# Modulation rows multiplied in attention, the next layer's h built in PSUM, squares added on GpSimd

## What was changed

1. Modulation rows are multiplied during attention. `MOD_AT` now lies between steps 8 and 45, sums and turns at 20 to 23, 33 to 36 and 52 to 55. Row buffers and partial sums lie in `xy` tiles 0 to 3, which the mixers fill only later. SP issues the load of row n + 2 one step behind the product of row n. Layer 1 takes the middle eight steps (23 to 31).
2. The next h goes through PSUM: `make_scaled` reads the norm from the bank where TensorE spread it and writes into banks 3, 4, 6 (5, 7 for chunk 2). ScalarE's copies of the norm go.
3. In the second stretch, of both layers, the squares of st 17 to 22 are added by GpSimd, behind the low half of the weights of the next step. The last one stays with VectorE.
4. All low halves of h and y are made by VectorE. ScalarE's shifted copies go.
5. Spreading at st 17 stands ahead of the eighth tile, not the fifth.

```diff
-        mod_rows = (slots[:, 8, 0:D_MODEL], slots[:, 9, 0:D_MODEL])
-        mod_part = (slots[:, 5, 0:D_MODEL], slots[:, 7, 0:D_MODEL])
...
-        MOD_AT = [62 + r for r in range(KT)] + [72 + r for r in range(KT)] + [84 + r for r in range(KT)]
-        SUM_AT = {70: (0, 0), 71: (0, 1), 80: (1, 0), 81: (1, 1), 92: (2, 0), 93: (2, 1)}
+        mod_rows = (xy[:, 0, 0:D_MODEL], xy[:, 1, 0:D_MODEL])
+        mod_part = (xy[:, 2, 0:D_MODEL], xy[:, 3, 0:D_MODEL])
...
+        MOD_AT = [8, 10, 11, 13, 14, 16, 17, 18] + [23, 24, 25, 26, 28, 29, 30, 31] + [37, 38, 39, 40, 41, 42, 44, 45]
+        SUM_AT = {20: (0, 0), 22: (0, 1), 33: (1, 0), 35: (1, 1), 52: (2, 0), 54: (2, 1)}
...
-        MAKE_AT = {17: (0, 2), 18: (2, 5), 19: (5, 8), 20: (8, 11), 21: (11, 14), 22: (14, 16)}
+        MAKE_AT = {17: (0, 3), 18: (3, 6), 19: (6, 9), 20: (9, 12), 21: (12, 15), 22: (15, 16)}
         SPREAD = (5, 7, 6)
+        SCALED = ((3, 4, 6), (5, 7))
+        def rstd_at(layer, c):
+            return rstd_all[:, cols_of(c)] if layer == 0 else psum[:, SPREAD[c], 0:CH]
+        def scaled_at(layer, c, k):
+            if layer == 0:
+                return slots[:, 3 + k, cols_of(c)]
+            banks = SCALED[c == 2]
+            return psum[:, banks[(KT * c + k) % len(banks)], 0:CH]
...
-                at = mod_at(layer, g + 1)
-                if at is not None and g + 1 not in MOD_AT[:2]:
-                    load_mod(at)
+                at = mod_at(layer, g - 1)
+                if at is not None and at + 2 < 3 * KT + KT * layer:
+                    load_mod(at + 2)
...
-                if OUT_0 - 3 <= g < OUT_0:
-                    c = g - (OUT_0 - 3)
-                    for at in POOL_Y:
...
+                if 17 < g - OUT_0 < len(OUT_STEPS):
+                    st = g - OUT_0 - 1
+                    pool.wait_ge(s.x_sq, st + 1)
+                    pool.wait_ge(s.sq_added, squares_in(st) - 1)
+                    nc.gpsimd.tensor_tensor(squares[:, cols_of(2)], squares[:, cols_of(2)], square[:, cols_of(2)],
+                                            ALU.add).then_inc(s.sq_added, 1)
...
+                if to > 0 and KT * c + k >= banks:
+                    dve.wait_ge(signals[to].h_lo_ready, KT * c + k - banks + 1)
                 for cols, cnd in pieces(c):
-                    last = nc.vector.scalar_tensor_tensor(slots[:, 3 + k, cols], xy[:, k, cols],
-                                                          mods[:, to, KT + k, cnd:cnd + 1], rstd_all[:, cols],
+                    at = part_of(c, cols)
+                    last = nc.vector.scalar_tensor_tensor(scaled_at(to, c, k)[:, at], xy[:, k, cols],
+                                                          mods[:, to, KT + k, cnd:cnd + 1], rstd_at(to, c)[:, at],
                                                           ALU.mult, ALU.mult)
...
-                if st not in (0, 16):
+                if 0 < st < 16:
                     add_squares(st - 1)
```

More of the change, by code:

```diff
@@ L575, in build, with part_of @@
         N_SPLIT = 2 * KT
-        MAKE_AT = {17: (0, 2), 18: (2, 5), 19: (5, 8), 20: (8, 11), 21: (11, 14), 22: (14, 16)}
+        MAKE_AT = {17: (0, 3), 18: (3, 6), 19: (6, 9), 20: (9, 12), 21: (12, 15), 22: (15, 16)}
         SPREAD = (5, 7, 6)
-        def pool_low(layer, k):
-            return layer == 0 and k % 2 == 1
-        def low_count(layer, c, k):
-            return sum(pool_low(layer, j) == pool_low(layer, k) for j in range(KT)) * c + sum(
-                pool_low(layer, j) == pool_low(layer, k) for j in range(k + 1))
+        SCALED = ((3, 4, 6), (5, 7))
[6 more added lines that the diff above has]
+            return psum[:, banks[(KT * c + k) % len(banks)], 0:CH]
+        def part_of(c, cols):
+            return slice(cols.start - c * CH, cols.stop - c * CH)
         def squares_in(st):
@@ L657, in sync_layer @@
                     sp.dma_start(vD(0)[:, V_CACHE], cdv[layer, :, 0, :]).then_inc(s.cache0_in, 16)
+                    if layer > 0:
+                        sp.wait_ge(signals[layer - 1].x_saved, 16 * 2 * KT)
+                    for at in range(2):
+                        load_mod(3 * KT * layer + at)
                 if g == 17:
@@ L702, in sync_layer @@
                     load_rope(layer + 1)
-                at = mod_at(layer, g + 1)
-                if at is not None:
-                    load_mod(at)
                 if c > 0:
@@ L991, in scalar_layer @@
                 if layer < LAST:
-                    if st == 17:
-                        for b in range(2):
-                            copy_rstd(s.rstd_copied, s.rstd_ready, 3 * (b + 1), b, SPREAD[b])
+                    if st == len(OUT_STEPS) - 1:
+                        high_half(act, layer + 1, 1)
                     for at in range(*MAKE_AT[st]) if st in MAKE_AT else ():
@@ L1304, in mods_at @@
                     settle()
-                    tell(nc.vector.tensor_copy(mod_row[:, cnd * 256:(cnd + 1) * 256],
-                                               psum[:, BANK_O, P:P + 256]), s.mod_copied)
+                    for f in range(2):
+                        last = nc.vector.tensor_copy(mod_row[f], psum[:, BANK_O, (f + 1) * P:(f + 2) * P])
+                    tell(last, s.mod_copied)
                 if turn_mod_at(layer, g):
@@ L1540, in add_squares @@
                 dve.wait_ge(s.x_sq, st + 1)
-                settle()
-                tell(nc.vector.tensor_tensor(squares[:, cols], squares[:, cols], square[:, cols], ALU.add), s.sq_added)
+                dve.wait_ge(s.sq_added, squares_in(st) - 1)
+                nc.vector.tensor_tensor(squares[:, cols], squares[:, cols], square[:, cols], ALU.add
+                                        ).then_inc(s.sq_added, 1)
             for st, (f, c) in enumerate(OUT_STEPS):
```

110 lines of the change are left out of this document (36 added, 74 removed).

## The program it belongs to

```python
mod = silu(cond) @ w_mod + b_mod
shift, scale, gate = split(mod, 3)
h = rmsnorm(x, g) * (1 + scale) + shift
parts = split(h @ w_in, 15)
# A: 128 x 128 position mixing; B: gated convolution of width 3
# C: windowed attention with rope; D: neighbourhood attention on the grid
y = concat(A, B, C, D)              # each with its own silu gate
x = x + gate * (y @ w_out)
...
out = rmsnorm(x, final_g)           # after two layers
```

## Where the time went without the edit

| what | us |
|---|---|
| median of 3 runs | 1297.11 (1295.48 to 1299.42) |
| the profiled execution, own time | 1296.8 |
| its span | 1295.0 |
| TensorE busy | 1198.0 |
| VectorE busy | 661.5 |
| ScalarE busy | 446.3 |
| GpSimd busy | 396.6 |

### One profiled run, no edit

The page is one execution under the profiler, slowest core; times in us unless marked ns, Lnnn a source line. Parts: engine busy times, 40 slices in busy tenths (PEclk is TensorE's granted clock), DMA queues, the critical chain, the costliest instruction groups (busy, mean ns, idle before and its releaser), DMA issues.

```text
span 1295.0 us, 20351 instructions
## 1 busy us (share of the span) xinstructions
PE 1198.0 (93%) x8010; PEld 1112.9 (86%) x8010; DVE 661.5 (51%) x1393; ACT 446.3 (34%) x1022; POOL 396.6 (31%) x314
## 2 busy tenths in 40 slices
PE   2789999999999979896987999999999999799995
PEld 0589999889889979795987999998898999799995
DVE  3754544342435667676487254433424456516457
ACT  3453444453441111231244235544534411014221
POOL 0443410243411122342341424014424112226342
PEclk9899999999999989897898999999999999899998
DMA  8411100121111244254342111001202013322324
GB/s 344 173 39 33 58 26 29 50 71 47 55 44 34 98 146 162 70 203 130 123 140 75 56 34 60 20 33 62 72 30 70 30 37 130 114 74 86 113 92 159
DMA packets 42863, 110.82 MB, mean 86 GB/s; under 512 B 6032, under 2 KB 21520, under 8 KB 41488
## 3 DMA queue, kind: packets, MB, share of 16 engines
q1 hardware_dynamic: 38736, 105.58, 24.0%
q10 hardware_dynamic: 4032, 3.93, 0.9%
HBM read 99.27 MB, written 10.22 MB: 85 GB/s over the span
## 4 chain that ended last, share of the span: by engine, by line
PE 48%; DVE 6%; DMA 1%; POOL 1%; ACT 1%; issue 1%; SPq 0%; DVEq 0%; ACTq 0%
PE psum L1009 39%; PE psum L1023 3%; PE psum L1045 3%; PE psum L1033 2%; DMA slots<-in_w_mod 1%; DVE prob L1542 1%; DVE slots L1294 1%; POOL w_lo L306 1%; DVE slots L1255 1%; DVE h_lo L1483 1%; DVE xy L1554 1%; PE psum L1053 1%; PE psum L190 0%; PE psum L1152 0%; PE psum L1071 0%
## 5 line engine op out<-in xcount | busy, mean ns | idle before, releaser
L1009 PE MATMUL psum<-h_hi,w_hi 128*128 128x384 f32 x1728 | 602.6, 349 | 16.9 <-POOL w_lo L306 5.4
L1009 PE MATMUL psum<-h_hi,w_lo 128*128 128x384 f32 x1728 | 584.4, 338 | 0.0
L1009 PE MATMUL psum<-h_lo,w_hi 128*128 128x384 f32 x1728 | 584.3, 338 | 0.0
L306 POOL TENSOR_TENSOR w_lo<-w_raw,w_hi 128x512 fp32r<-128x512 f32 x144 | 208.4, 1469 | 618.7 <-ACT w_hi L300 618.7
L1009 PEld LDWEIGHTS psum<-h_hi,w_hi 128*128 128x128 f32 x1728 | 329.2, 191 | 46.2 <-issue 36.2
L1009 PEld LDWEIGHTS psum<-h_lo,w_hi 128*128 128x128 f32 x1728 | 329.9, 191 | 0.0
L1009 PEld LDWEIGHTS psum<-h_hi,w_lo 128*128 128x128 f32 x1728 | 329.1, 190 | 0.0
L300 ACT CAST w_hi<-w_raw 128x512 fp32r<-128x512 f32 x144 | 81.8, 617 | 194.2 <-PE psum L1009 168.5
L891 ACT ACTIVATE prob<-prob,stat 128x512 f32<-128x512 f32 (+2 forms) x144 | 96.8, 673 | 108.9 <-DVE stat L1452 108.3
L1452 DVE CUSTOM_DVE_ANT_0 prob<-psum,table 128x512 f32<-128x512 f32 (+1 forms) x72 | 43.7, 644 | 104.8 <-PE psum L1023 104.8
L1294 DVE SCALAR_TENSOR_TENSOR slots<-slots,silu 128x1024 f32<-128x1024 f32 x56 | 83.4, 1529 | 25.1 <-DMA slots<-in_w_mod 23.1
(11 more groups left out here) (105 smaller groups left out, 1057.7 us busy)
## 6 DMA issues: line engine op xcount, KB each, us to landing
w_raw<-in_w_tiles SPq DMA_DIRECT2D x72, 512.0 KB, 3.3
slots<-in_w_mod SPq DMA_DIRECT2D x32, 512.0 KB, 4.6
table<-in_rpb SPq DMA_DIRECT2D x48, 192.0 KB, 2.5
slots<-in_w_mod SPq DMA_DIRECT2D x8, 1024.0 KB, 6.9
table<-in_w_tiles SPq DMA_DIRECT2D x16, 512.0 KB, 3.6
xy<-in_xT SPq DMA_DIRECT2D x8, 576.0 KB, 7.5
slots<-in_xT SPq DMA_DIRECT2D x8, 384.0 KB, 5.8
x_kept<-xy SPq DMA_DIRECT2D x8, 384.0 KB, 5.4
```

What stands on the lines that cost most here:

```text
L306: nc.gpsimd.tensor_tensor(w_lo[:, w % 2, a:b], RAW[raw_at(w)][:, a:b], w_hi[:, w % 2, a:b], ALU.subtract).then_inc(s.lo_ready, 1)
L1009: last = nc.tensor.matmul(psum[:, bank, 0:CH], a[:, w % 2, k, :], h[:, k, cols], start=(k == order[0] and a is w_hi and h is h_hi), stop=( ...
```

## Forecast, written ahead of the run

TensorE, with work for 93% of the span, was taken to bound the kernel, so only its waits could give time back. 1296.8 - 40.4 - 1.9 - 4.4 + 1.0 + 2.7 = 1253.8, forecast 1254 us, range 1239 to 1268.

## Timing with the edit

The kernel now needs 4.0% less time.

The changed kernel takes **1243.66 us** (median of 4 runs, 1243.19 to 1245.92) against 1296.30 for the kernel before in the same comparison (1292.71 to 1299.42): a ratio of 0.9596, 95% interval 0.9579 to 0.9613. The forecast was 1254, the range 1239 to 1268. The profiled execution took 1243.19 us with a span of 1241.2, 53.8 less than the span before; the working predicted 43.0 less. So 10.8 us have to be found, and they need not lie in one place.

What follows compares the result with a forecast made beforehand.

Steps and rivals of the forecast that it cites:

- Rows into attention: Modulation rows moved from steps 62 to 95 into attention: -40.4 us if attention takes the 32 products for nothing.
- the sums and turns that moved along: The 8 sums and 8 turns stay TensorE's work and move with the rows: 6.9 + 3.2 = 10.1 us.
- VectorE's 42%: VectorE's busy share in attention, 134.7 of 321.08 us, given as reason for taking the full 40.4 us gain.
- attention pays: Rival: in attention each of 32 rows costs half a microsecond, +16 us, 1270 in all; chance 0.13.
- First low halves: Start of layer 0: low halves of the first h on VectorE alone, -1.9 us (0 to -3).
- Steps 100 and 101: The waits before the first token sums at step 100 keep their chain: 0 us.
- Last steps of layer 0: Next h through PSUM, squares on GpSimd: -4.4 us up to layer 1's third step, +1.0 for the clock.
- The ring: Last steps: ScalarE's cast, GpSimd's splitting and addition, ScalarE's square and high halves follow in turn, 7.2 us against 4.16 needed.
- The +1.0 for the clock: Last steps of layer 0: three waits of 3 us may bring on the lower clock, 0 to 2.5 us, +1.0 taken.
- a clock that stays low after each wait: Rival: steps at 1.2 GHz last up to 8.3 us, four add up to 4.4 us, 1258; chance 0.09.
- Layer 1's last steps: Squares on GpSimd in layer 1: 5.75 us a turn against 4.16, +2.7 us (0 to +6).
- the ring does not bind: Rival: GpSimd's addition fits in gaps; layer 0 gains 14 instead of 3.4, layer 1 loses nothing, 1241; chance 0.12.

Runs made afterwards that it cites:

- e4: The kernel before with only the modulation rows moved into attention (buffers, loads, sums and turns with them): 1256.61 us, ratio 0.9691.
- e10: The changed kernel with one more product a row in attention (factor 0, second condition only): 1260.40 us.
- e5: The kernel before with only the low halves of the first h all on VectorE: 1293.30 us, ratio 0.9977.
- e2: The changed kernel with VectorE's wait for its own writes put back ahead of each addition of a square: 1249.20 us.
- e3: The kernel before, VectorE waiting ahead of an addition of a square only for the addition before it, not all its own writes: 1290.65 us, ratio 0.9952.
- e11: The changed kernel with the last steps' squares on VectorE again, and its wait for own writes put back ahead of each addition: 1243.05 us.
- e7: The changed kernel with each row's two products in attention followed by the same two again (factor 0): 1285.28 us.
- e1: The changed kernel with GpSimd's addition of the square of the step before moved ahead of the splitting of the weight tile: 1231.87 us, ratio 0.9495.
- e6: The changed kernel with the squares of the last steps added on VectorE again, h still through PSUM: 1230.28 us, ratio 0.9487.
- e8: The changed kernel with GpSimd's addition ahead of the splitting, and step 100's token sums before the last block, not the fifth: 1230.88 us, ratio 0.9490.
- e9: The changed kernel with the last steps' squares on VectorE again, and the scaled part of the next h kept in SBUF: 1238.12 us.

## Review

### Why the prediction held, and where its steps were off

- **Rows into attention, -40.4.** Right: -41.9 in the profile, -42.0 by e4. Steps 62 to 95 are at the floor and attention took the products for nothing; only the sums and turns that moved along cost 8.6 instead of 10.1. But the reason given for "nothing" was weak: "VectorE's 42%" is a mean over 321 us, and what decides lies in single stretches. The fullest had 82% and held; e10 shows that it would not have held one product more. The rival "attention pays" was closer than its chance of 0.13 told.
- **First low halves, -1.9.** -2.7, and 3.2 by e5's times. From the end of the first low half to the end of the last VectorE took 27.2 us (47.10 to 74.33), where the working had 28.0 (49.2 to 77.2): that is the 0.8. The terms behind it, 77.2 + 0.5 + 4.2, add up to 81.9 and not to 82.1; by the trace this tail took 4.85.
- **Steps 100 and 101: "The waits before the first token sums (step 100) keep their chain: 0."** This is the step that failed: the two steps became 4.4 us shorter in layer 0 and 1.2 in layer 1, and TensorE's wait there fell by 1.24 us in each. I had read that L1542 takes 0.56 to 1.64 us and that the long ones lie beside GpSimd, and asked only whether the two overlap, not which begins first. A wait of 0.18 us had put the addition behind the splitting; its removal looked like bookkeeping and was worth 1.2 us of TensorE's wait a layer. e2 and e3 show it in both directions. The other 3 us of layer 0 are the granted clock, 0.79 before and 1.00 after; 1.6 of them belong to the one execution before, since kernels with the same wait took 14.8 there (e2, e4, e11) and not 16.4, and whether the clock falls at all differs from execution to execution (last section).
- **Last steps of layer 0, -4.4 and +1.0.** -5.7. The ring is there with the parts that were named, 6.89 us a turn instead of 7.2. The +1.0 for the clock did not come in this execution: three waits of 2.5 us left it at 1.00 (608 to 653 us), where 0.80 was granted before after one of 5.1. e2 and e10 had 1.00 there too, but e7, with the same waits, had 0.89 and took 47.30 us for this stretch, 2.1 more:

```profile
644.60:691.90 47.30, 40.49 (x205) 38.84 (x205) 28.24 (x69) 19.64 (x39) 23.52 (x20) 0.89 0.44 142
```

  So the term belongs in the sum as a chance and not as a fixed price; a clock that stays low after each wait, the rival, was seen in none of the four. The Trainium skill (TensorE: Matmul & The Clock Gate, HAM oscillation) describes waits for transfers between tiles after which every next tile starts cold; the waits of its case are longer than the 2.5 us here, so these rows do not test it.
- **Layer 1's last steps, +2.7.** +4.3 up to the end, with a ring of 5.68 us instead of 5.75 (the four terms named add up to 5.70). Steps 102 to 106 grew by 3.3, and in step 107, after the last wait, the clock did fall: its 24 products took 5.97 us instead of 4.3. That I had allowed for in layer 0 and not here. In e10 it fell as well (5.97), in e2 and e7 it did not (4.4).
- **The rival "the ring does not bind" gave 1241,** nearer to 1243.7 than the forecast, and is refuted all the same: the ring binds, and without it the kernel takes 1231.9. The number came near by other gains.
- **Not the change's: 2.1 us ahead of step 0.** The 18 sums of the first norm, which no edit touches, took 2.14 us in this execution, and 3.97 in the kernel before and in e1, e6, e7 and e8, whose first product came between 48.6 and 51.3 us. From 30 to 40 us the granted clock was 0.83 here and 0.66 before: it is this execution's clock, and luck.

Of the 10.8 us between 43.0 and 53.8, step 100 makes 5.6, the last steps of layer 0 2.3, the clock at the start 2.1, the moved sums 1.5 and the first low halves 0.8; the last steps of layer 1 take 1.6 back. The 2.1, and 1.6 of the 5.6, are the clock of single executions and nothing that the change did; with the 1.0 for a clock that fell in one of four executions, more than a third of the miss is of this kind.

### What to carry to other kernels

When two engines hold each other up, look at which instruction begins first and by how much, and treat any edit that shifts a start by 0.1 us (a removed wait for own writes, another order in a queue) as an edit with a price. Before moving work to a less busy engine, follow the ring of queue orders that it closes: here the same 1.0 us addition cost 13.4 us on GpSimd behind the splitting and almost nothing ahead of it, or on VectorE. And judge room stretch by stretch where the work goes, the fullest first, not by the share over the stage.

### What the runs showed of the chip that was not expected

- **Who begins first.** In the traces of all thirteen kernels 122 additions (both inputs in SBUF) begin 0.09 to 0.24 us ahead of GpSimd's splitting, and every one takes 0.54 or 0.55 us; 82 begin 0.05 to 0.13 us after it, and every one takes 1.58 to 1.64; of 11 that begin 0.02 or 0.03 after it three take 0.55 and eight 1.68 or 1.69. Another 16 begin 0.21 to 0.30 after it and take 1.41 to 1.50. All additions of the changed kernel, to be read against the earlier trace rows (duration ns min/median/max, first and last start):

```profile
L1520 DVE TENSOR_TENSOR prob<-prob,slots x30: 548/550/1099, 547.0 to 1227.8; 128x384 f32<-128x384 f32 x30
```

  The Trainium skill says it in SBUF — State Buffer, Who interferes with whom: "Issue order, not op shape, decides who blocks." The traces agree, in both directions: the splitting that began second took 3.12 us, the one that began first, in the kernel before, 2.84.
- **A wait for own writes** moved the next VectorE instruction's start from 0.08 us before the end of the last one to 0.10 after it (0.13 in e2): 0.18 us.
- **The clock is not a function of the wait.** In the changed kernel steps 100 and 101 have the same wait of the sums in both layers (between the starts of two products lie 2.41 and 2.46 us); then the clock stayed at 1.00 in layer 0 and fell in layer 1:

```profile
596.15:608.20 12.05, 11.34 (x74) 10.92 (x74) 8.75 (x26) 3.08 (x6) 5.68 (x4) 1.00 0.35 101
...
1182.70:1196.29 13.59, 12.88 (x74) 12.56 (x74) 6.62 (x26) 3.24 (x6) 5.66 (x4) 0.87 0.20 65
```

  In e1 it was the other way round (13.55 and 12.04), in e6 it stayed up in both layers (12.04), in e7, e9 and e10 it fell in both (13.55 to 13.59): with one and the same wait it fell in 8 places of 12. With the longer gap, 3.65 us and more, it fell in 8 of 10 (before, e2, e4, e5, e11). There the pair took 13.26 where it stayed up in e2, and mostly 14.8 where it fell; in e5's layer 0, where it stayed up too, the pair took 14.83 because the spread waited 1.3 us, as in e3. A part at the lower level, 1.2 GHz, costs 1.5 us here, and no run tells when it is granted.
